# Dilated stage: one projection over prompt and sample tokens in 5 chunks of 416 columns, in place of 4 chunks of 512 and a projection of its own for the samples

**Trace summary.** The page is one execution under the profiler, slowest core; times in us unless marked ns, Lnnn a source line. Parts: engine busy times, 40 slices in busy tenths (PEclk is TensorE's granted clock), DMA queues, the critical chain, the costliest instruction groups (busy, mean ns, idle before and its releaser), DMA issues. The chain is left out here.

```text
span 3664.6 us, 48402 instructions
## 1 busy us (share of the span) xinstructions
PE 3392.5 (93%) x18024; PEld 2877.3 (79%) x18024; DVE 1320.5 (36%) x3384; ACT 1071.3 (29%) x2169; POOL 665.1 (18%) x614
## 2 busy tenths in 40 slices
PE   7899999999999999999999489999993999979799
PEld 7777777777778877899999367777772999979787
DVE  5222333222232223123222366666631434533333
ACT  5322222222222222112222245566561111110121
POOL 0000000000000000000000145666573233223200
PEclk9999999999999998999999699999995666779899
DMA  4533123332323331223332200000116676555343
GB/s 137 161 110 123 61 92 116 126 120 64 96 90 111 102 103 45 77 94 123 129 129 91 77 13 19 20 20 20 23 25 206 209 257 229 179 170 205 125 138 118
DMA packets 247520, 398.47 MB, mean 109 GB/s; under 512 B 41160, under 2 KB 200744, under 8 KB 241304
## 3 DMA queue, kind: packets, MB, share of 16 engines
q1 hardware_dynamic: 231448, 234.20, 21.2%
q0 software_dynamic: 15856, 161.36, 12.4%
HBM read 314.78 MB, written 168.80 MB: 132 GB/s over the span
## 5 line engine op out<-in xcount | busy, mean ns | idle before, releaser
L107 PE MATMUL dil_J<-all_xT_hi,dil_w_hi 128*128 128x512 f32 x1152 | 473.2, 411 | 14.7 <-DVE dil_w_lo L712 12.1
L109 PE MATMUL dil_J<-all_xT_hi,dil_w_lo 128*128 128x512 f32 x1152 | 455.2, 395 | 0.0
L108 PE MATMUL dil_J<-all_xT_lo,dil_w_hi 128*128 128x512 f32 x1152 | 454.5, 395 | 0.0
L1313 POOL TENSOR_TENSOR mla_p_lo<-mla_p,mla_p_hi 128x512 fp32r<-128x512 f32 (+1 forms) x320 | 362.4, 1136 | 276.5 <-ACT mla_p_hi L1401 271.6
L107 PE MATMUL gate_ps<-all_xT_hi,gate_w_hi 128*128 128x416 f32 x960 | 339.8, 354 | 9.0 <-DVE gate_w_lo L988 9.0
L108 PE MATMUL gate_ps<-all_xT_lo,gate_w_hi 128*128 128x416 f32 x960 | 337.0, 351 | 0.0
L109 PE MATMUL gate_ps<-all_xT_hi,gate_w_lo 128*128 128x416 f32 x960 | 336.7, 351 | 0.0
L737 DVE CUSTOM_DVE_ANT_0 dil_sm<-dil_S,dil_bias 128x256 f32<-128x256 f32 (+1 forms) x384 | 125.0, 363 | 496.6 <-PE dil_S L829 426.7
L683 ACT ACTIVATE dil_sm<-dil_sm,dil_neg 128x256 f32<-128x256 f32 (+1 forms) x384 | 156.6, 455 | 482.0 <-DVE dil_neg L743 482.0
L107 PEld LDWEIGHTS dil_J<-all_xT_hi,dil_w_hi 128*128 128x128 f32 x1152 | 217.4, 189 | 68.7 <-issue 14.2
L109 PEld LDWEIGHTS dil_J<-all_xT_hi,dil_w_lo 128*128 128x128 f32 x1152 | 216.7, 188 | 50.1
(11 more groups left out here) (284 smaller groups left out, 6526.6 us busy)
## 6 DMA issues: line engine op xcount, KB each, us to landing
out_win_sample<-in_state_win POOLq DMA_DIRECT2D x8, 8128.0 KB, 26.8
smp_kv<-in_state_win SPq DMA_DIRECT2D x72, 512.0 KB
scr_gates<-gate_out POOLq DMA_DIRECT2D x24, 1040.0 KB, 4.7
smp_qb<-scr_hs SPq DMA_DIRECT2D x32, 768.0 KB, 15.7
dil_raw<-in_w_in SPq DMA_DIRECT2D x36, 512.0 KB, 4.0
proj_gm<-scr_gates SPq DMA_DIRECT2D x40, 416.0 KB, 3.3
out_win_sample<-in_state_win POOLq DMA_DIRECT2D x8, 1984.0 KB, 11.4
scr_oa<-dil_rec SPq DMA_DIRECT2D x192, 66.0 KB, 1.6
```

Of the source, the lines that this page charges most:

```text
L107: pe.matmul(out, w[0], x[0], start=first, stop=False)
L108: pe.matmul(out, w[0], x[1], start=False, stop=False)
L109: return pe.matmul(out, w[1], x[0], start=False, stop=last)
L1313: pool.tensor_tensor(pl[b][:, q0:512], p[:, b, q0:512], ph[b][:, q0:512].bitcast(F32), ALU.subtract).then_inc(p_lo, 1)
```

**Starting point.**

| | before |
|---|---|
| time, median of three | 3661.58 us |
| profiled execution, its own time | 3666.15 us |
| span of the profiled execution | 3664.6 us |
| TensorE (PE) busy | 3392.5 us (93%) |
| weight loads (PEld) busy | 2877.3 us (79%) |
| VectorE (DVE) busy | 1320.5 us (36%) |
| ScalarE (ACT) busy | 1071.3 us (29%) |
| mean granted TensorE clock | 0.928 of full speed |
| first to last projection of the dilated stage | 142.7 to 1430.0 us of the span |

**Reference program.**

```python
D_MODEL, SEQ, DEC_BATCH, DEC_SEQ = 1024, 2048, 8, 4
A_GROUPS = ((128, 1), (512, 4), (2048, 16))            # (window, dilation)
A_QKV = A_N_GROUPS * A_HEADS * A_HEAD_DIM              # 3 * 8 * 64 = 1536
...
def _layer_prompt(x, params, slopes):
    qa, ka, va, za, cq, ckv_raw, kpe_raw, zb, ma, mb = _split_in(rms_norm(x, g_pre) @ w_in)
    shp = (B, S, A_N_GROUPS, A_HEADS, A_HEAD_DIM)
    qa, ka, va = qa.reshape(shp), ka.reshape(shp), va.reshape(shp)
    for g, (window, dil) in enumerate(A_GROUPS):
        o, lse = _dilated_prompt(qa[:, :, g], ka[:, :, g], va[:, :, g], window, dil, slopes[g])
        kv = jnp.stack([ka[:, :, g], va[:, :, g]], axis=2)
        win_new.append(kv[:, S - min(window, S):])
...
def _layer_sample(x, cache_ckv, cache_kpe, win_states, page_table, params, slopes):
    qa, ka, va, za, cq, ckv_raw, kpe_raw, zb, ma, mb = _split_in(rms_norm(x, g_pre) @ w_in)
    ...
        kv_all = jnp.concatenate([buf, jnp.stack([ka[:, :, g], va[:, :, g]], axis=2)], axis=1)
        o, lse = _dilated_sample(qa[:, :, g], kv_all[:, :, 0], kv_all[:, :, 1], n_buf, window, dil, slopes[g])
```

**Change tried.** The three projections of a pair run over all 2080 columns of `xT` in 5 chunks of 416. A pair then has 30 ticks instead of 24, and the attention of the pair before still takes ticks 0 to 18. `sample` is gone: the last 32 columns of `kT` (values, then keys) and of `qT` (queries, kept there unscaled by a second ScalarE instruction) hold the samples turned, and three small transpositions per pair (`turn_samples`, in ticks 12, 21 and 1 of the next pair) turn them into rows through the shared banks `T`. `qT` and `kT` are 2080 columns long. The stage of the gates, which already runs in 5 chunks of 416, and all other stages are unchanged.

```diff
+        kT = [m.sb(f"kT{b}", [P, TOK]) for b in range(2)]
         v = [m.sb(f"v{b}", [P, NT, VW]) for b in range(2)]
         sm = [m.sb(f"sm{b}", [P, 2, 2 * P]) for b in range(2)]
...
@@ -430,8 +430,8 @@
 
         raw_in, bias_in, ones_set = m.sem("raw_in"), m.sem("bias_in"), m.sem("ones_set")
         w_hi, w_lo = m.sem("w_hi"), m.sem("w_lo")
-        vT_ready, k_ready, q_ready, hs_ready = (m.sem(n) for n in ("vT_ready", "k_ready", "q_ready", "hs_ready"))
-        vT_out, k_out, q_out, hs_out = (m.sem(n) for n in ("vT_out", "k_out", "q_out", "hs_out"))
+        vT_ready, k_ready, q_ready = (m.sem(n) for n in ("vT_ready", "k_ready", "q_ready"))
+        vT_out, k_out, q_out = (m.sem(n) for n in ("vT_out", "k_out", "q_out"))
         kn_stored = [m.sem(f"kn_stored{b}") for b in range(2)]
         v_stored = [m.sem(f"v_stored{b}") for b in range(2)]
         hs_stored = m.sem("hs_stored")
@@ -443,10 +443,14 @@
 
         PAIRS = NG * 4
         NU = NT
-        TICKS = 24
+        CH = 5
+        WIDTH = TOK // CH
+        assert WIDTH * CH == TOK and WIDTH <= 512
+        TICKS = 3 * 2 * CH
         TURN_LAG, VALUE_LAG = 2, 3
-        V_TICK, KN_TICK = 9, 18
-        KEY_TICKS = (11, 12, 14, 16)
+        V_TICK, KN_TICK = 11, 22
+        HS_TICKS = {12: 0, 21: 1, 1: 2}
+        KEY_TICKS = (13, 14, 16, 18, 20)
         ORDER = (2, 1, 0)
         KN_TILES = [min(w_, SEQ) // P for w_, _ in GROUPS]
         KN = [-(-n // 4) for n in KN_TILES]
@@ -467,12 +471,30 @@
                         for j in range(2):
                             at["v", s, 2 * (tick - V_TICK) + j] = count
                             count += 1
+                    if tick in HS_TICKS and 0 <= s - (HS_TICKS[tick] == 2) < PAIRS:
+                        at["h", s - (HS_TICKS[tick] == 2), HS_TICKS[tick]] = count
+                        count += 1
                     if s < PAIRS and 0 <= tick - KN_TICK < KN[group(s)]:
                         at["k", s, tick - KN_TICK] = count
                         count += 1
             return at
 
         SLOT = turn_slots()
+
+        def sample_turn(s, tick):
+
+            if tick not in HS_TICKS:
+                return None
+            n = s - (HS_TICKS[tick] == 2)
+            return (n, HS_TICKS[tick]) if 0 <= n < PAIRS else None
+
+        def columns(k):
+
+            return slice(k * WIDTH, (k + 1) * WIDTH)
+
+        def bank(i, k):
+
+            return (i * CH + k) % 2
 
         def kn_before(n, place):
...
@@ -567,8 +589,10 @@
                         store_record(s - 1, tick - VALUE_LAG - 1)
                     if tick == 20 and 0 < s < PAIRS:
                         load_bias(s)
-                    if tick == 2 and 0 < s:
-                        sp.wait_ge(hs_out, s * 3)
+                    if tick == 3 and 0 < s:
+                        for which in range(3):
+                            i = SLOT["h", s - 1, which]
+                            sp.wait_ge(t_out[i % 2], i // 2 + 1)
                         g, hp = group(s - 1), (s - 1) % 4
                         for which in range(3):
...
@@ -632,6 +656,13 @@
                             if s < 2:
                                 eng.wait_ge(ones_set, s + 1)
                             copy(v[s % 2][:, 4 * j:4 * j + 4, 2:2 + P], T[:, me, :, :]).then_inc(t_out[me], 1)
+                if sample_turn(s, tick):
+                    n, which = sample_turn(s, tick)
+                    i = SLOT["h", n, which]
+                    if i % 2 == me:
+                        eng.wait_ge(t_ready, i + 1)
+                        waits(eng, hs_stored, n * 48)
+                        copy(hs[:, ORDER[which], :], T[0:NS, me, 0, :]).then_inc(t_out[me], 1)
                 if s < PAIRS and 0 <= tick - KN_TICK < KN[group(s)]:
                     j = tick - KN_TICK
...
@@ -646,7 +677,8 @@
                 def high(i):
 
                     act.wait_ge(raw_in, i * 16 + 16)
-                    waits(act, hs_ready, i - 1)
+                    if i >= 2:
+                        act.wait_ge((vT_ready, k_ready, q_ready)[(i - 2) % 3], ((i - 2) // 3 + 1) * CH)
                     act.activation(w[i % 2][0][:, :, :], raw[:, :, :], ACT.Copy).then_inc(w_hi, 1)
 
                 high(0)
@@ -656,23 +688,22 @@
 
                 def values_staged(n, k):
 
-                    act.wait_ge(vT_ready, n * 4 + k + 1)
+                    act.wait_ge(vT_ready, n * CH + k + 1)
                     waits(act, s_ready, (n - 1) * NU)
-                    act.activation(kT[n % 2][:, k * 512:(k + 1) * 512], J[:, k % 2 ^ n * 3 % 2, :], ACT.Copy)\
+                    act.activation(kT[n % 2][:, columns(k)], J[:, bank(n * 3, k), 0:WIDTH], ACT.Copy)\
                         .then_inc(vT_out, 1)
 
                 def queries(n, k):
 
-                    act.wait_ge(q_ready, n * 4 + k + 1)
+                    act.wait_ge(q_ready, n * CH + k + 1)
                     waits(act, s_ready, n * NU)
-                    act.activation(qT[:, k * 512:(k + 1) * 512], J[:, k % 2 ^ (n * 3 + 2) % 2, :], ACT.Copy,
+                    if k == CH - 1:
+                        if n:
+                            act.wait_ge(t_ready, SLOT["h", n - 1, 2] + 1)
+                        act.activation(qT[:, SEQ:TOK], J[:, bank(n * 3 + 2, k), WIDTH - NS:WIDTH], ACT.Copy)
+                    kept = slice(k * WIDTH, min((k + 1) * WIDTH, SEQ))
+                    act.activation(qT[:, kept], J[:, bank(n * 3 + 2, k), 0:kept.stop - kept.start], ACT.Copy,
                                    scale=A_SCALE).then_inc(q_out, 1)
-
-                def samples(i):
-
-                    act.wait_ge(hs_ready, i + 1)
-                    waits(act, hs_stored, i // 3 * 48)
-                    act.activation(hs[:, ORDER[i % 3], :], J[0:NS, i % 2, 0:P], ACT.Copy).then_inc(hs_out, 1)
 
                 def exps(n, u):
...
@@ -716,10 +744,10 @@
 
                 def keys(n, k):
 
-                    dve.wait_ge(k_ready, n * 4 + k + 1)
+                    dve.wait_ge(k_ready, n * CH + k + 1)
                     if k == 0:
-                        dve.wait_ge(t_ready, SLOT["v", n, 3] + 1)
-                    dve.tensor_copy(kT[n % 2][:, k * 512:(k + 1) * 512], J[:, k % 2 ^ (n * 3 + 1) % 2, :])\
+                        dve.wait_ge(t_ready, SLOT["h", n, 0] + 1)
+                    dve.tensor_copy(kT[n % 2][:, columns(k)], J[:, bank(n * 3 + 1, k), 0:WIDTH])\
                         .then_inc(k_out, 1)
 
                 def mask(n, u):
...
@@ -771,45 +799,42 @@
                 def project(n, o, k, half):
 
                     i = n * 3 + o
-                    bank = k % 2 ^ i % 2
+                    outs = (vT_out, k_out, q_out)
                     if half == 0:
                         if k == 0:
                             pe.wait_ge(w_lo, i + 1)
                         if k >= 2:
-                            pe.wait_ge((vT_out, k_out, q_out)[o], n * 4 + k - 1)
-                        elif k == 1:
-                            waits(pe, hs_out, i)
+                            pe.wait_ge(outs[o], n * CH + k - 1)
                         elif i > 0:
-                            pe.wait_ge((q_out, vT_out, k_out)[o], (i - 1) // 3 * 4 + 4)
+                            pe.wait_ge(outs[o - 1], (i - 1) // 3 * CH + CH - 1 + k)
                     for c in range(4 * half, 4 * half + 4):
-                        last = split_matmul(pe, J[:, bank, :], [w[i % 2][h][:, c, :] for h in range(2)],
-                                            [xT[h][:, c, k * 512:(k + 1) * 512] for h in range(2)],
+                        last = split_matmul(pe, J[:, bank(i, k), 0:WIDTH], [w[i % 2][h][:, c, :] for h in range(2)],
+                                            [xT[h][:, c, columns(k)] for h in range(2)],
                                             c == 0, c == KC - 1)
                     if half:
                         last.then_inc((vT_ready, k_ready, q_ready)[o], 1)
 
-                def sample(n, o):
-
-                    i = n * 3 + o
-                    pe.wait_ge((vT_out, k_out, q_out)[o], n * 4 + 3)
-                    for c in range(KC):
-                        last = split_matmul(pe, J[0:NS, i % 2, 0:P], [xs[h][:, c, :] for h in range(2)],
-                                            [w[i % 2][h][:, c, :] for h in range(2)], c == 0, c == KC - 1)
-                    last.then_inc(hs_ready, 1)
-
                 def turn_values(n, j):
 
                     i = SLOT["v", n, j]
-                    pe.wait_ge(vT_out, n * 4 + 4)
+                    pe.wait_ge(vT_out, n * CH + CH)
                     waits(pe, t_out[i % 2], i // 2)
                     for q in range(4):
                         last = pe.transpose(T[:, i % 2, q, :], kT[n % 2][:, tokens(group(n), 4 * j + q)], ident[:, :])
                     last.then_inc(t_ready, 1)
 
+                def turn_samples(n, which):
+
+                    i = SLOT["h", n, which]
+                    pe.wait_ge((vT_out, k_out, q_out)[which], n * CH + CH)
```

(39 more changed lines are left out.)

**After the run.** The edit cost 0.61% of the run time.

The changed kernel takes 3684.32 us (median of 20 runs, 3660.7 to 3702.09) against 3656.86 us before (median of 20, 3640.6 to 3682.36). The ratio is 1.0061 with a 95% interval of 1.0044 to 1.0079: it is slower by 0.6%, some 22 us.

What follows compares the result with a forecast made beforehand. TensorE was taken to bound the dilated stage, busy 1266.42 of 1287.30 us. A 34 us gain less 14 us (7 transpositions, 4 buffer wait, 3 stalls) gave about 20 us net, so 3641 us, range 3624 to 3659.

Steps and rivals of the forecast that it cites:

- The gain in multiplications: Dilated stage's 36 projections: 120 multiplications of 416 columns replace 96 of 512 plus 24 small; 23.8 to 22.8 us each, 34 us saved.
- the small transpositions and their wait: On TensorE in the dilated stage: 36 new small transpositions at 0.2 us, 7 us, plus 4 us waiting for a buffer.
- the wait that was foreseen at 4: Transposition behind the value transpositions waits for a buffer filled two transpositions before: 0.3 us in 12 pairs, 4 us.
- those seven stalls may grow by about a microsecond each; I take 3 us: TensorE's waits for the mask, held by attention record stores: 18.4 us before, growing as ticks shorten by 0.5 us; 3 us charged.
- The way to the other side that was named: Shorter attention ticks uncover mask, exponential and transposition: 0.25 us in 16 x 12 ticks, 48 us, about 3690; slower by over 0.5%: 0.08.

**Why the prediction was wrong.**

The forecast was 3641 us, with a range of 3624 to 3659, and 55% for faster; the kernel takes 3684.32 us, 0.6% more than before.

**The main cause.** In pairs 1 to 7 of the dilated stage an 8 MB copy of window state runs for 27 us beside the attention, and the small stores of the attention records, 66 KB each, don't land before it is through: one issued at 571.96 us landed at 592. With six record buffers the mask of the seventh block waits for the first of these stores, and TensorE for the mask. The time of the release hangs on the copy and not on TensorE's work. The change made six ticks between the copy's start and this point 0.5 us shorter each, so TensorE arrives after 23.9 us instead of 26.9 and stands the difference; and each of these seven stalls is followed by a stretch at half clock. That eats the whole gain. The 0.6% by which the kernel is slower takes a second part as well: the store of the sample rows, which the change put under the copy, is worth 10.7 us of the stage, against 20.7 us by which it grew. With that store moved out of the copy again the kernel took 3671.26 us, 1.0016 of the time before, neither faster nor slower by what can be measured. With 8 buffers in place of 6 the stalls vanish, and the same change makes the kernel faster, 3609.92 against 3639.58 us.

**The gain in multiplications, 34 us less 11 us for the small transpositions and their wait: right in kind, too small by 7.7 us.** It took 0.190 us for a multiplication of 416 columns, from the gates, and 0.233 us for one of 512. The changed stage has 0.189. With the stalls out of both kernels, by 8 record buffers, the stage became 30.7 us shorter, against 23 us by these terms. Summed from each start on TensorE to the next, the projections of that stage take 883.8 us before and 843.5 after, so the gain is 40.3 us. By the forecast's own figures, 23.8 less 22.8 us for each of 36 projections, it would have been 36 and not 34; the rest is that a projection took 24.55 us before, not 23.8, and 23.43 after. Against it stand 9 us: the 36 small transpositions, taken at 0.2 us each, took 0.06 us each, 2.1 us in all, and the other transpositions of values and keys took 37.9 us instead of 31.0, 4.3 us of it the wait that was foreseen at 4. The Trainium skill, "TensorE: Matmul & The Clock Gate", section "Wait — 56ns, not 53.3ns?", gives columns divided by 2.4 GHz plus 2.5 ns for back-to-back multiplications, by which 512 and 416 columns would take an estimated 216 and 176 ns; here, each with a weight load of its own, they took 233 and 189, and the measurement decides.

**The step that failed: "those seven stalls may grow by about a microsecond each; I take 3 us".** The stall was seen, its releaser too, and that the transfers wouldn't get faster. But the growth was sized by a tick or two for each stall, and then set at 3 us for all seven, less than half of that. Between the start of the copy and the scores that wait lie six shortened ticks, 6 x 0.5 = 3.0 us, and all of it turns into waiting, as the release doesn't move. In the seven pairs the stalls grew from 18.3 to 47.6 us. With the store of the sample rows taken out of the copy they still made 41.9 us, so the shorter ticks account for 23.6 us of idle time, eight times what was set down for it, and the moved store for 5.7. The last three pairs, without a stall before (0.6 us at most), got 1.8 to 2.4 us each.

**A part of the change that the forecast put at nothing: the store of the sample rows, moved from tick 2 to tick 3.** It went behind the start of the copy, where its three 16 KB stores held SyncE's queue for 13.45 us and the release came 2.0 us later after the copy's start. Put into the kernel before by itself it raised the stalls by 6.7 us and made the stage 10.6 us longer; taken out of the changed kernel it gave back 10.7 us. Both are read from one trace each, and the whole time of the first did not change measurably (ratio 1.0005, 0.9977 to 1.0033).

**The clock was left out.** A stall of this length is paid twice. After the 8.6 us of pair 4 TensorE ran at a granted clock of 0.50 for another 7.2 us, that is 1.2 instead of 2.4 GHz; after the 3.5 us of before, for 5.4 us. In the kernel before the clock stayed at 1.00 in pairs 5 to 7, whose stalls were 2.2, 0.5 and 0.9 us; in the changed one these became 4.9 to 5.5 us, and the clock of the pairs fell to 0.97. In all, the stalls cost 77.6 us of the changed stage, for 54 us of idle time, and 26.2 us of the stage before, for 18.4: half as much again. 77.6 - 26.2 = 51.4 us of new loss less 30.7 us of gain is the 20.7 us by which the stage grew. Of the 51.4 us the moved store has some 10.7 and the shorter ticks the other 41. The Trainium skill, "TensorE: Matmul & The Clock Gate", section "HAM oscillation — how this bites in real kernels", describes the same: waits for transfers send the engine back to half rate, and half of the throttled time is lost. The trace agrees, with 3.6 us lost in the 7.2 us behind that stall.

**The way to the other side that was named did not happen.** It was that mask, exponential and transposition would have no cover in shorter ticks, at 0.25 us in every tick, 3690 us. The time is near, the mechanism isn't: with 8 buffers the ticks are as short and a microsecond of waits at the scores is left, while the transpositions of the attention take as long as before. The sign came out wrong through one wait a pair, not through many small ones.

**What shows that it is a race.** With 2.9 us of idle multiplications a pair put back between the copy's start and the stall, 31 us of added work, the kernel took 3672.19 us, 1.0039 of the time before, and was no slower than the changed one at 1.0061. With nothing changed but the start of the copy, two ticks earlier, it took 3623.2 us, 0.9907 of the time before.

**What to carry to other kernels.**

Where an engine waits for an event whose time it doesn't set, such as a ring buffer freed by a store that stands behind a large transfer, work saved between the start of that transfer and the wait gives nothing back, and the wait eats it. Before a stage is made faster, take every wait that already shows in it, read from the trace when its releaser's cause began, count all the ticks in between that get shorter, and charge the stall half as much again if the clock falls behind it. Two more buffers in the ring, or the transfer started earlier, belong to the change and not to a later one. And a store that the change moves is part of it too: look what is already under way on the DMA queues at its new place.

**What the runs showed of the hardware.**

- A transfer's landing can hang on another queue's load. While the 8 MB copy ran, in the kernel before, a 66 KB record store took up to 20.5 us to land where 1.6 us is the median, and a 512 KB weight load 24.7 us where 4.0 is. Which of two leaves first decides: in the first pair of the changed kernel a weight load that left 1.4 us ahead of the copy landed after 3.9 us, and one that left 0.1 us behind it, in the kernel with the store of the sample rows moved out of the copy, after 29.5 us. The Trainium skill, "DMA: Bandwidth & Descriptors", section "Queues, rings and completion order", says that the semaphore increment of a transfer lands only after every earlier write from the same DMA engine, across its queues. The trace agrees in that the release stayed at 29.6 to 31.7 us after the copy's issue, a little behind its landing (26.6 to 28.9 us for its two parts, each from its own issue), whether the first record left 8.6, 9.5, 18.9 or 24.6 us after that issue. No run here tells this rule apart from plain sharing of bandwidth.
- The issue itself was held up: three 16 KB stores occupied the SyncE queue for 13.45 us under the copy, against 1.25 us ahead of it.
- 31 us of added multiplications cost no time that could be measured. The seven pairs with the copy became 10.8 us shorter in the trace, although they held 20 us more work: their stalls fell by 24.4 us, and the granted clock of pairs 5 to 7 rose from 0.97 to 0.99 and 1.00.
